# Layer 0's U, T0 and T1 weights: from every second slot in plain fp32 to every slot split into a high and a low part

## The chip, the cores and the metric

The kernel runs on the 8 cores of one Trainium2 chip. Every core runs the same program on its own 64 of the 512 tokens (with the tokens before them that the causal parts need) and reads all weights from HBM. The metric is the device time of the slowest core, in microseconds (us), as the median over runs. Two runs of the kernel before gave 697.92 and 701.23 us, median 699.57 us.

## The reference, cut to what is computed

Two layers, each of this form (biases and norms shortened), then a final norm:

```
h = rmsnorm(x, g_mix) * (1 + sc_m) + sh_m              # sh, sc, gt: six vectors from silu(c) @ w_ada
z = h @ w_in + b_in                                    # 1024 -> 8192: u, v, p, a, a_gate, gates
y_a = spatial_gating(gelu(u), gelu(v)) @ w_pa
y_b = multiscale_pool(p) @ w_pb
y_c = conformer_conv(a, a_gate) @ w_pc                 # GLU, depthwise conv of width 31, layernorm, swish
x = x + gt_m * ((g0 * y_a + g1 * y_b + g2 * y_c) @ w_out)    # g0, g1, g2 = sigmoid(gates)
h = rmsnorm(x, g_ffn) * (1 + sc_f) + sh_f
g, u = split(h @ w_ffn_in)                             # 1024 -> 2 x 2816
x = x + gt_f * ((silu(g) * u) @ w_ffn_out)
```

All data are fp32.

## The kernel before

**Blocks, units and slots.** The weights come as a fixed stream of 212 units of 1 MB (128 partitions x 2048 fp32). A block of `w_in` (512 output columns) has two units; a unit has two slots of 128x1024; a slot has two 128x512 pieces, one for each of two k-tiles. 168 units are such weights, 44 are pieces of `w_ada`, needed only for the vectors, and stand between the blocks. `BLOCKS` gives the order in each layer: G0 A0 G1 A1 V0 V1 P0 P1 U0 U1 T00 T01 T10 PA0 PA1 POOL T11 T20 PB0 PB1 T21 PC0 PC1 OUT0 OUT1, then the FFN. U are the columns of u, T0, T1 and T2 those of the three gates (T00 and T01 are the two halves of T0).

**The transfers.** SP issues the stream in order (L539) into `raw`, a ring of 10 units. Before it issues unit n it waits until TensorE has used unit n-10. So the queue of issued transfers gets shorter when TensorE is late.

**The products.** In layer 0 a token tile W has 128 tokens; G, A, V and P run for a second tile E too. There `products` (L1257 and after) works in one of two ways. A split slot has three matmuls per k-tile: high part of the activations by high part of the weights (L1275), low by high (L1276), high by low (L1277), all in the one-pass type fp32r. ScalarE makes the high part `whi` (L560, a copy that rounds), VectorE the low part `wlo` (L826, raw minus high, written over the raw slot). A direct slot has one plain fp32 matmul per k-tile on the raw weights and `h_whole` (L1267), recorded as two, and needs neither ScalarE nor VectorE. In layer 1 nearly all blocks run direct with the tile's 64 tokens on half of the array (L1265).

**Who sets the order.** `WHOLE_H` names the blocks of layer 0 whose even slots are direct; `direct`, `SPLIT`, `PLACE`, `hi_done` and `lo_done` follow from it. `whi` is a ring of 7 slots: the copy of a slot waits until TensorE has used the split slot 7 places before it. On VectorE `feed` walks the slots in order, at most 6 slots ahead of the block (`AHEAD`), and behind each slot's subtraction stand the steps of the depthwise convolution (L949, L953; `CONV_AT` spreads them over the slots up to T20, direct or not). Around them stand the layernorm of v (L1080 to L1082), the product of u (L1092), the low parts of activations (L930) and the merges (L1118). Each engine works strictly in its order.

**Three places later in layer 0.** After PB0 the mean and the variance of the convolution go from VectorE to TensorE (L1392), ScalarE and back. After OUT1 come the residual (L986, L988), the norm, the four `w_ada` units ahead of FG0 and the transposes of the FFN's input. After FO the same happens ahead of layer 1.

Of the kernel before, what the change touches and what calls it, by code (L numbers as in the profile page):

```python
# [126 lines left out]
                                          ("T20", "T21", "PC0", "PC1", "OUT0", "OUT1"), ("FO",))) for b in names}  # L127
FFN_STAGE = 5

WHOLE_H = ("U0", "U1", "T00", "T01", "T10", "T11")  # L130


AHEAD = ((3, 6, 6, 6, 2, 6), (6, 6, 6, 6, 4, 6))
# [14 lines left out]
def paired(l, b):  # L148

    return l == DEPTH - 1 and b not in BOTH_TILES  # L150


def direct(s):

    _, l, b, _ = WEIGHT_UNITS[s // 2]
    return paired(l, b) or (b in WHOLE_H and s % 2 == 0)

# [1514 lines left out]
```

## Time and profile before

| | |
|---|---|
| median of 2 runs | 699.57 us (697.92 to 701.23) |
| the profiled execution: its own time | 692.73 us |
| its span, slowest core (core 5) | 690.9 us; all cores 686.3 to 690.9 us |
| mean granted TensorE clock, core 5 | 0.945 |
| PE / DVE / ACT busy | 572.6 / 471.4 / 310.2 us |
| DMA | 226.61 MB, mean 328 GB/s |

PE is TensorE, DVE VectorE, ACT ScalarE, SP the engine that issues the transfers. In a timeline a row's first number is the start in us from the span's start, the second how long it took. Matmuls overlap, so the pace of TensorE is read from the distance of starts and not from the durations.

### The profile page before, as it was taken

Reading aid. Unit: us, or ns where it says so; the run is one execution under the profiler, and the core shown is the slowest. Engines: PE = TensorE matmul, PEld = TensorE weight load, DVE = VectorE, ACT = ScalarE, POOL = GpSimd, SP = SyncE. Lnnn points to the kernel's source line nnn. Section 1 sums busy time; section 2 is a strip of 40 time slices with the busy share of each in tenths; the row PEclk is TensorE's granted clock in tenths of the full one; section 3 lists DMA queues with packets and bytes.
Section 4 is the critical chain, followed back from the end, with each engine's and each line's share of the span. In section 5 each row is a group of like instructions: output and inputs, shape, how many; then the busy total and the mean of one; then the engine's idle time right before and its main releaser. Section 6 shows DMA issues by size and latency. Waiting matters only on the chain.

```text
span 690.9 us, 8246 instructions; the slowest of 8 cores (686.3 to 690.9 us)
## 1 busy us (share of the span) xinstructions
PE 572.6 (83%) x3050; PEld 368.7 (53%) x3050; DVE 471.4 (68%) x960; ACT 310.2 (45%) x415; POOL 0.2 (0%) x4
## 2 busy tenths in 40 slices
PE   2469999999999889758999994999988965967663
PEld 0147778765577666446888773877443412322210
DVE  4344689999999859559889686989998325221103
ACT  1125464563352768327888644775232421212100
POOL 0000000000000000000000000000000000000000
PEclk9958999999999999998999996999988999899998
DMA  8999999999999999999999999999999999999991
GB/s 234 342 324 321 341 343 346 338 325 331 309 326 342 345 343 339 325 343 344 343 345 347 346 348 344 341 328 337 346 344 338 331 342 345 342 340 336 339 341 36
DMA packets 31851, 226.61 MB, mean 328 GB/s; under 512 B 3592, under 2 KB 3720, under 8 KB 4676
## 3 DMA queue, kind: packets, MB, share of 16 engines
q1 hardware_dynamic: 31812, 226.10, 96.9%
q8 instruction: 24, 0.39, 0.2%
q14 instruction: 15, 0.12, 0.1%
HBM read 225.82 MB, written 0.26 MB: 327 GB/s over the span
## 4 chain that ended last, share of the span: by engine, by line
PE 38%; DMA 28%; DVE 27%; ACT 3%; issue 2%; SPq 1%; DVEq 0%; ACTq 0%
DMA raw<-weights_in 28%; DVE conv L953 10%; PE psum L1275 8%; DVE wlo L826 8%; PE psum L1277 7%; PE psum L1276 7%; PE psum L1265 5%; PE psum L1338 2%; PE psum L1267 2%; PE psum L1255 1%; ACT whi L560 1%; PE psum L1392 1%; PE psum L1461 1%; DVE h_whole L902 1%; DVE bn L1060 1%
## 5 line engine op out<-in xcount | busy, mean ns | idle before, releaser
L826 DVE TENSOR_TENSOR wlo<-raw,whi 128x1024 fp32r<-128x1024 f32 x184 | 216.9, 1217 | 31.4 <-ACT whi L560 30.8
L560 ACT CAST whi<-raw 128x1024 fp32r<-128x1024 f32 x184 | 185.5, 1051 | 82.1 <-DMA raw<-weights_in 62.4
L1275 PE MATMUL psum<-whi,h 128*128 128x512 f32 x256 | 108.9, 426 | 15.5 <-DVE wlo L826 13.0
L953 DVE SCALAR_TENSOR_TENSOR conv<-zc,col,conv 128x128 f32<-128x128 f32 (+1 forms) x480 | 115.6, 310 | 0.3
L1277 PE MATMUL psum<-wlo,h 128*128 128x512 f32 x256 | 102.9, 402 | 0.0
L1276 PE MATMUL psum<-whi,h 128*128 128x512 f32 x256 | 102.7, 401 | 0.0
L1338 PE MATMUL psum<-raw,cact 128*32 128x256 f32 x768 | 54.9, 418 | 27.9 <-DMA raw<-weights_in 15.3
L570 ACT COPY half<-psum 64x512 f32<-64x512 f32 x38 | 21.9, 577 | 103.3 <-PE psum L1265 99.7
L1275 PEld LDWEIGHTS psum<-whi,h 128*128 128x128 f32 x256 | 50.2, 196 | 31.1 <-issue 17.3
L1276 PEld LDWEIGHTS psum<-whi,h 128*128 128x128 f32 x256 | 50.4, 197 | 12.3 <-issue 2.2
L1265 PE MATMUL psum<-raw,h_all 128*64 128x512 f32 x176 | 42.8, 616 | 16.0 <-DMA raw<-weights_in 15.6
L1277 PEld LDWEIGHTS psum<-wlo,h 128*128 128x128 f32 x256 | 49.9, 195 | 11.3
L1338 PEld LDWEIGHTS psum<-raw,cact 128*32 128x32 f32 x768 | 22.4, 116 | 53.5 <-issue 21.7
L860 DVE TENSOR_TENSOR half<-psum,half 64x512 f32<-64x512 f32 x14 | 9.7, 695 | 48.8 <-ACT half L570 48.7
L1265 PEld LDWEIGHTS psum<-raw,h_all 128*64 128x64 f32 x176 | 12.6, 140 | 43.1 <-issue 30.5
L1265 PE MATMUL psum<-raw,h_whole 128*64 128x512 f32 x128 | 30.9, 620 | 1.5 <-DMA raw<-weights_in 1.5
L1265 PE MATMUL psum<-raw,act_all 128*64 128x512 f32 x88 | 21.3, 603 | 9.6 <-DMA raw<-weights_in 9.6
L1271 PE MATMUL psum<-whi,h_e 128*128 128x512 f32 x64 | 25.0, 390 | 0.0
L1272 PE MATMUL psum<-wlo,h_e 128*128 128x512 f32 x64 | 24.9, 389 | 0.0
L986 DVE TENSOR_TENSOR tmp_b<-psum,gt_f 128x512 f32<-128x512 f32 (+1 forms) x3 | 2.1, 693 | 31.6 <-PE psum L1265 29.5
L1267 PE MATMUL psum<-raw,h_whole 128*128 128x512 f32 x48 | 22.5, 592 | 0.0
L1255 PE MATMUL psum<-fix,tmp_a 128*128 128x128 f32 x48 | 8.4, 328 | 16.4 <-DVE tmp_a L892 14.5
(213 smaller groups left out, 698.5 us busy)
## 6 DMA issues: line engine op xcount, KB each, us to landing
raw<-weights_in SPq DMA_DIRECT2D x212, 1024.0 KB, 16.8
ws_t<-ws_in SPq DMA_DIRECT2D x2, 512.0 KB, 22.6
fix<-fixed_in SPq DMA_DIRECT2D x1, 704.0 KB, 31.5
x_w<-x_in SPq DMA_DIRECT2D x1, 512.0 KB, 13.9
col<-cols_in SPq DMA_DIRECT2D x1, 336.0 KB, 14.4
x_e<-x_in SPq DMA_DIRECT2D x1, 256.0 KB, 15.1
ws_t<-ws_in SPq DMA_DIRECT2D x1, 256.0 KB, 30.7
y_out<-tmp_a SPq DMA_DIRECT2D x2, 128.0 KB, 2.3
```

The lines of the kernel that those rows point to most:

```text
L560: nc.scalar.copy(hi_slot(s), raw_slot(s)).then_inc(*hi_done.up(s))
L570: nc.scalar.copy(blk(half, k % 2)[P - OWN:P, :], acc_bank(l, b, t)[0:OWN, :]).then_inc(*half_moved.up(l, b, t))
L826: V.tensor_tensor(lo_slot(s), raw_slot(s), hi_slot(s).bitcast(f32), ALU.subtract).then_inc(*lo_done.up(s))
L953: i = V.scalar_tensor_tensor(out=a, in0=zs, scalar=w, in1=a, op0=ALU.mult, op1=ALU.add)
L1265: return pe.matmul(to[side * OWN:(side + 1) * OWN, :], all_, w_all, start=start, stop=stop)
L1267: return pe.matmul(to, blk(h_whole, k, P), w_all, start=start, stop=stop)
L1271: pe.matmul(to, both, w_hi, start=start, stop=False)
L1272: return pe.matmul(to, both, w_lo, start=False, stop=stop)
L1275: pe.matmul(to, hi, w_hi, start=start, stop=False)
L1276: pe.matmul(to, lo, w_hi, start=False, stop=False)
L1277: return pe.matmul(to, hi, w_lo, start=False, stop=stop)
L1338: i = pe.matmul(bank(ADA_BANK)[32 * j:32 * j + 32, 0:QUARTER], c1(cact, kt).to_broadcast([P, 32]), blk(w, 4 * (kt % 2) + j, QUARTER), star ...
```

## The change

`WHOLE_H` becomes empty. It is read in one place, `direct`:

```
-WHOLE_H = ("U0", "U1", "T00", "T01", "T10", "T11")
+WHOLE_H = ()
...
 def direct(s):
     _, l, b, _ = WEIGHT_UNITS[s // 2]
     return paired(l, b) or (b in WHOLE_H and s % 2 == 0)
```

Six blocks have 24 slots; 12 of them were direct, now none is. Layer 1 and the stream of transfers stay as they are.

VectorE at the beginning of U0 (the first row of each list follows the layernorm of v's tile W; `wlo` is a slot's low part, `conv` the convolution's steps). Before:

```order
L1082 TENSOR_TENSOR v_w<-v_w,ln_gb 128x1024
L826 TENSOR_TENSOR wlo<-raw,whi 128x1024
L953 SCALAR_TENSOR_TENSOR conv<-zc,col,conv 128x128 x8
L826 TENSOR_TENSOR wlo<-raw,whi 128x1024
L953 SCALAR_TENSOR_TENSOR conv<-zc,col,conv 128x128 x8
L860 TENSOR_TENSOR p_e<-psum,half 64x512
```

Now:

```order
L1082 TENSOR_TENSOR v_w<-v_w,ln_gb 128x1024
L826 TENSOR_TENSOR wlo<-raw,whi 128x1024
L953 SCALAR_TENSOR_TENSOR conv<-zc,col,conv 128x128 x4
L826 TENSOR_TENSOR wlo<-raw,whi 128x1024
L953 SCALAR_TENSOR_TENSOR conv<-zc,col,conv 128x128 x4
L826 TENSOR_TENSOR wlo<-raw,whi 128x1024
L953 SCALAR_TENSOR_TENSOR conv<-zc,col,conv 128x128 x4
L826 TENSOR_TENSOR wlo<-raw,whi 128x1024
L953 SCALAR_TENSOR_TENSOR conv<-zc,col,conv 128x128 x4
L860 TENSOR_TENSOR p_e<-psum,half 64x512
```

The convolution's steps are as many as before; a subtraction stands ahead of each four instead of each eight.

ScalarE from the last row of `ln_gb` to T00's sigmoid (`whi` is a slot's high part), one piece of the difference:

```order
 L631 COPY ln_gb<-psum 128x512
-L560 CAST whi<-raw 128x1024 x3
+L560 CAST whi<-raw 128x1024 x4
 L688 COPY p_w<-psum 128x512
 L570 COPY half<-psum 64x512
-L560 CAST whi<-raw 128x1024 x2
+L560 CAST whi<-raw 128x1024 x4
 L688 COPY p_w<-psum 128x512
 L570 COPY half<-psum 64x512
 L580 COPY ada_part<-psum 128x256
-L560 CAST whi<-raw 128x1024 x2
+L560 CAST whi<-raw 128x1024 x4
```

The added copies stand in the same groups as the old ones, ahead of the copies of p and of the half sums.

TensorE at the beginning of U0, behind its bias row (L1292). Before:

```order
L1338 MATMUL psum<-raw,cact 32x256 x8
L1292 MATMUL psum<-brow_95,sel 128x512
L1267 MATMUL psum<-raw,h_whole 128x512 x2
L1275 MATMUL psum<-whi,h 128x512
L1276 MATMUL psum<-whi,h 128x512
L1277 MATMUL psum<-wlo,h 128x512
```

Now:

```order
L1338 MATMUL psum<-raw,cact 32x256 x8
L1292 MATMUL psum<-brow_95,sel 128x512
L1275 MATMUL psum<-whi,h 128x512
L1276 MATMUL psum<-whi,h 128x512
L1277 MATMUL psum<-wlo,h 128x512
L1275 MATMUL psum<-whi,h 128x512
L1276 MATMUL psum<-whi,h 128x512
L1277 MATMUL psum<-wlo,h 128x512
```

The direct slot's two plain fp32 matmuls have become six of the split kind, and the first of them waits for `wlo` of the block's first slot, where it waited for the transfer alone.

## Rows read from the trace of the kernel before

**Rows 1.** The page: span, busy times, the transfers' queue, chain by engine.

```profile
span 690.9 us, 8246 instructions; the slowest of 8 cores (686.3 to 690.9 us)
...
PE 572.6 (83%) x3050; PEld 368.7 (53%) x3050; DVE 471.4 (68%) x960; ACT 310.2 (45%) x415; POOL 0.2 (0%) x4
...
q1 hardware_dynamic: 31812, 226.10, 96.9%
...
PE 38%; DMA 28%; DVE 27%; ACT 3%; issue 2%; SPq 1%; DVEq 0%; ACTq 0%
```

**Rows 2.** Stretches: length, busy PE, PEld, DVE, ACT, POOL, clock, DMA share, GB/s.

```profile
88.00:112.00 24.00, 24.00 (x141) 18.33 (x140) 23.68 (x59) 12.49 (x16) 0.00 (x0) 1.00 0.99 345
...
151.00:187.00 36.00, 34.27 (x179) 20.98 (x170) 35.70 (x94) 14.05 (x17) 0.00 (x0) 1.00 0.97 318
187.00:226.00 39.00, 38.37 (x247) 27.52 (x245) 36.90 (x86) 19.19 (x31) 0.00 (x0) 1.00 1.00 334
...
300.00:413.00 113.00, 103.08 (x507) 83.47 (x508) 95.72 (x106) 79.49 (x92) 0.00 (x0) 0.97 1.00 345
413.00:540.00 127.00, 112.17 (x590) 69.34 (x590) 110.93 (x330) 60.19 (x84) 0.00 (x0) 0.91 1.00 340
```

**Rows 3.** The chain that ended last, its last wait for a transfer.

```profile
652.25 27.06 DMA raw<-weights_in
...
679.45 1.95 PE psum L1265 x8
```

**Rows 4.** TensorE's timeline in T00 (start, length, instruction).

```profile
176.20 1.88 PE L1267 MATMUL psum<-raw,h_whole 128*128 128x512 f32 x4
...
178.62 0.39 PE L1275 MATMUL psum<-whi,h 128*128 128x512 f32 x1
178.84 0.39 PE L1276 MATMUL psum<-whi,h 128*128 128x512 f32 x1
179.07 0.40 PE L1277 MATMUL psum<-wlo,h 128*128 128x512 f32 x1
```

**Rows 5.** VectorE's timeline: U1's last slot, a slot of T01, T11's last slot.

```profile
164.88 1.22 DVE L826 TENSOR_TENSOR wlo<-raw,whi 128x1024 fp32r<-128x1024 f32 x1
...
176.33 1.22 DVE L826 TENSOR_TENSOR wlo<-raw,whi 128x1024 fp32r<-128x1024 f32 x1
177.47 2.18 DVE L953 SCALAR_TENSOR_TENSOR conv<-zc,col,conv 128x128 f32<-128x128 f32 x8
...
217.36 1.22 DVE L826 TENSOR_TENSOR wlo<-raw,whi 128x1024 fp32r<-128x1024 f32 x1
```

**Rows 6.** ScalarE's timeline: copies for U1's last slot and the next.

```profile
151.96 1.99 ACT L560 CAST whi<-raw 128x1024 fp32r<-128x1024 f32 x2
```

**Rows 7.** TensorE's timeline: the same two last slots, U1 and T11.

```profile
166.15 0.49 PE L1275 MATMUL psum<-whi,h 128*128 128x512 f32 x1
...
223.74 0.47 PE L1275 MATMUL psum<-whi,h 128*128 128x512 f32 x1
```

**Rows 8.** VectorE's timeline: its first wait behind T11, one behind the variance.

```profile
227.00 1.23 DVE L826 TENSOR_TENSOR wlo<-raw,whi 128x1024 fp32r<-128x1024 f32 x1 [3.00 <-ACT whi L560]
...
250.10 1.23 DVE L826 TENSOR_TENSOR wlo<-raw,whi 128x1024 fp32r<-128x1024 f32 x1 [5.62 <-ACT whi L560]
```

**Rows 9.** Transfers issued at 150.5, 176.4, 203 and 264.5 us: KB, us to landing.

```profile
raw<-weights_in SPq DMA_DIRECT2D x1, 1024.0 KB, 6.3
...
raw<-weights_in SPq DMA_DIRECT2D x1, 1024.0 KB, 6.9
...
raw<-weights_in SPq DMA_DIRECT2D x1, 1024.0 KB, 9.4
...
raw<-weights_in SPq DMA_DIRECT2D x1, 1024.0 KB, 12.6
```

**Rows 10.** Behind OUT1: timelines of TensorE, ScalarE and VectorE.

```profile
298.72 0.39 PE L1277 MATMUL psum<-wlo,mg 128*128 128x512 f32 x1
...
299.61 1.99 ACT L560 CAST whi<-raw 128x1024 fp32r<-128x1024 f32 x2 [8.55 <-DMA raw<-weights_in]
...
300.68 1.23 DVE L826 TENSOR_TENSOR wlo<-raw,whi 128x1024 fp32r<-128x1024 f32 x1 [6.82 <-ACT whi L560]
...
306.27 0.68 DVE L986 TENSOR_TENSOR tmp_b<-psum,gt_m 128x512 f32<-128x512 f32 x1
```

**Rows 11.** Transfers issued at 318.5 and 434.4 us: KB, us to landing.

```profile
raw<-weights_in SPq DMA_DIRECT2D x1, 1024.0 KB, 12.7
...
raw<-weights_in SPq DMA_DIRECT2D x1, 1024.0 KB, 12.8
```

**Rows 12.** ScalarE's timeline ahead of layer 1's first block.

```profile
420.04 1.04 ACT L560 CAST whi<-raw 128x1024 fp32r<-128x1024 f32 x1 [1.50 <-DMA raw<-weights_in]
```

More of the change, by code:

```diff
@@ L128 @@
 FFN_STAGE = 5
-WHOLE_H = ("U0", "U1", "T00", "T01", "T10", "T11")
+WHOLE_H = ()
 AHEAD = ((3, 6, 6, 6, 2, 6), (6, 6, 6, 6, 4, 6))
```

## The prediction

> **What bounds the kernel now.** I read the page first: TensorE is busy 83% of the span, VectorE 68%, but the transfers' queue 96.9%, for 226.10 MB [rows 1]. The chain by engine looks mixed (PE 38%, DMA 28%, DVE 27%), since where a transfer is issued by a product's end the chain walks on along the engines. So I read the stretches: behind the first 100 us the DMA share is 0.97 to 1.00 in every one of them, at 345 GB/s where all is well [rows 2]. The reader should see that the stream hardly ever stops, in the stretches where TensorE and VectorE are full as in those where they idle, and that the end waits for its last unit: issued at 652.25, landed 27 us later, then eight products and the last norm [rows 3]. At 345 GB/s a unit of 1.05 MB takes 3.04 us. The kernel's time is the stream's time. An engine that is late costs only what it makes the stream lose, and it makes it lose something when a unit is issued so late that the queue of issued units runs dry.
>
> The same view shows the weak place: 151 to 187 us, the blocks U0 to T01, moved 318 GB/s at a share of 0.97, and there TensorE (34.27 of 36 us) and VectorE (35.70 of 36) are both full [rows 2].
>
> **The change part by part.**
>
> TensorE. A direct slot's four records start at 176.20; the six starts of the split slot behind it lie 0.23 us apart, the last at 179.07 [rows 4]. Two direct-plus-split pairs are thus 3.10 us long (176.20 to 179.30), of which six times 0.23 = 1.38 are the split slot and 1.72 the direct one. A split slot instead of a direct one saves 0.34 us, 12 of them 4.1 us. The trace shows so four passes of 0.43 us against six of 0.23.
>
> The Trainium skill, page "FP8 and Floating Point Precision", section "TensorE Precision Notes", says that true fp32 takes four passes through the array, high and low by high and low; by that rule leaving out the low-by-low pass would save a quarter of the 1.72 us, 0.43 us a slot and 5.2 us in all. The row's 0.34 stands in my sum.
>
> VectorE. A subtraction takes 1.22 us by its record, 1.14 by the distance to the next start (176.33 to 177.47) [rows 5]. Twelve more are 13.7 us, in a stretch where VectorE has no gap: 35.70 of 36 us, then 36.90 of 39 [rows 2]. The convolution's steps behind direct slots stay. So VectorE comes out of T11 13.7 us late.
>
> ScalarE. Twelve copies at 1.99/2 = 1.00 us are 12 us, but it is busy 14.05 of 36 us and 19.19 of 39 [rows 2], and it is far ahead: of the two copies at 151.96 the first, ended by 153.0, is that of U1's last slot, whose subtraction starts at 164.88 [rows 5, 6]. I cost them at nothing. Without that lead each would cost its 1.00 us on top.
>
> How late TensorE gets. At U1's last slot VectorE ends at 166.10 and TensorE starts at 166.15, so there is no lead, and four subtractions are new by then (the even slots of U0 and U1): 4 x 1.14 = 4.6 us late [rows 5, 7]. In T00 it is about 4.0, since the 32 mixing products stand between and two slots save 0.34 each. At T11's last slot the subtraction ends at 218.58 and TensorE starts at 223.74: 5.2 us of lead, so 13.7 - 5.2 = 8.5 us late [rows 5, 7]. Behind it VectorE idles 3.00 us at 227.00, which it won't any more, so it is 10.7 us late, and the blocks PB0 to OUT1 hang on it: first on its subtractions, then on mean and variance, behind which it waits 5.62 us for ScalarE [rows 8]. Between 8.5 and 10.7 I take the middle, 9.6 us late from PB0 to OUT1. Queued behind the late products on TensorE are the `w_ada` units and the releases for SP, and so the issues.
>
> What the stream loses. An issue is as late as TensorE, a landing isn't as long as the queue holds. The unit issued at 176.4 landed after 6.9 us; 4.0 us later it would have 2.9. The one issued at 264.5 landed after 12.6; 9.6 later it would have 3.0 [rows 9]. Both are under the 3.04 us of pure transfer. What a late unit needs at least, no row shows alone: above 3.04, and not above 6.3, the least of the stretch, landed without a gap at 150.5 [rows 9]. Near 176 us, with 6.9, the stream already lost a little (318 GB/s). I take 6.8, as near to that row as the trace allows, and get 6.8 - 2.9 = 3.9 and 6.8 - 3.0 = 3.8 us. The two don't add: once the stream is 3.9 us late every later unit has that much more queue. The bounds: with 3.04 it would be 0.1 us, and the most is the whole lag, 9.6 us, since with a stream as late as TensorE the queue is as deep as before. I take 3.8.
>
> The Trainium skill, page "DMA: Bandwidth & Descriptors", section on what a DMA costs, gives about 2 us of fixed time beside the bytes; with the row's 3.04 us this would make 5.1 us for a unit alone, an estimate, and a loss of 2.1 us. No row here shows a unit alone.
>
> Where TensorE's 9.6 us go. OUT1's last product ends near 299; ScalarE gets FG0's first unit at 299.61 after 8.55 us of waiting for it, VectorE idles 6.82 us behind that and takes OUT1 only at 306.27 [rows 10]. So 7.2 us of the lag vanish where the engines wait for the stream anyway; 2.4 are left, less than the stream's own 3.8. The same once more ahead of layer 1, where ScalarE waits for a unit until 420.04 [rows 12]. Between them the least depths are 12.7 and 12.8 us [rows 11], where engines and stream are equally late and nothing more is lost. From there the shift of 3.8 us goes to the end: 345 and 340 GB/s leave nothing to win back [rows 2].
>
> The sum: 13.7 on VectorE, minus 4.1 on TensorE (not on the path), comes out as +3.8 at the end: 692.7 + 3.8 = 696.5 us for the profiled execution. That one lies 6.8 us under the median of the runs shown, 699.6; on the median it is 703.4 us.
>
> **The rivals.**
>
> *Hidden by the queue.* A late unit needs little more than its 3.04 us, the loss is 0 to 1 us: 699.6 to 700.6. For it: 6.3 us at 150.5 without a gap [rows 9]. Against: 318 GB/s in just this stretch [rows 2].
>
> *The whole lag paid.* A shallow queue moves less, as 318 GB/s against 345 show, and it is shallow from 165 to 290 us; then the stream slips until it is as late as TensorE: +9.6, 709.2 us. Against: 187 to 226 us, with 9.4 us to landing at 203, moved 334 [rows 2, 9].
>
> *Slower by over 2%.* The ring `whi` holds 7 slots; before, direct slots took none, so it reached twice as far. If it now makes ScalarE wait for TensorE at every slot, each added slot costs copy and subtraction in series, 12 x (1.00 + 1.14) = 25.7 us, TensorE is 25.7 - 5.2 = 20.5 us late behind T11, and the unit issued at 203 with 9.4 us to landing [rows 9] leaves 20.5 - (9.4 - 6.8) = 17.9 us of it to the stream: 717.5 us. It decides where VectorE's lead over TensorE would exceed 7 slots, so that it meets the ring. Against: VectorE is the late one, and 11.9 us lie between the end of its copy and its subtraction in U1 [rows 5, 6].
>
> *Faster.* TensorE's 4.1 us count and VectorE's lead covers its part. Then the stream's loss in 151 to 187 us would shrink, at most (345 - 318)/345 x 36 = 2.8 us: 696.8. Against: TensorE waited 0 us from VectorE's end in U1 [rows 5, 7]. By the four-pass rule above TensorE would gain 5.2 us and not 4.1; the bound of 2.8 stays.
>
> **How the numbers follow.** Forecast (loss of 1 to 7 us) 0.62; hidden 0.14; whole lag 0.15; slower by the ring 0.05; faster 0.04. The predicted time is the forecast's, 703.4 us. The range takes in the hidden case down to 699.0 and most of the whole lag, to 709.0. About 2% (14 us) is what a measurement of this kernel can tell from no change: only the ring's case is beyond it, and a little for a whole lag above 10.7: slower 0.06, faster 0.02, same 0.92.
>
> **What would show it.** Right: 196 subtractions; VectorE without a gap from 150 to about 243 us; waits of TensorE for `wlo` in U0, U1 and POOL to PB0; T11 about 8.5 us later; units issued in 165 to 290 us landing after 6 to 9 us; FG0's first product about 4 us later, and the same 4 us in every later row. Wrong: if FG0's first product moves by under 1 us (hidden) or by 9 (whole lag), if VectorE waits for `whi` inside U0 to T11 (ring), or if the rate behind 300 us differs from 345 GB/s.

## The result and the profile after

The changed kernel takes 705.35 us (median of 11 runs, 700.73 to 713.37), the kernel before on the same chip 698.19 us (10 runs, 691.54 to 703.63). The ratio is 1.0117, with an interval of 1.0066 to 1.0169: by this ratio some 8.2 us slower, where 3.8 were forecast. Where a comparison below has no ratio, one die of the chip ran at a lower granted clock (0.86 to 0.90) in all runs of the kernel, and only the cores of the other die are read.

The page of after, the lines that answer to [rows 1], and the group of the subtractions:

```profile
span 703.7 us, 8330 instructions; the slowest of 8 cores (694.8 to 703.7 us)
...
PE 589.9 (84%) x3074; PEld 388.1 (55%) x3074; DVE 486.0 (69%) x972; ACT 324.7 (46%) x427; POOL 0.2 (0%) x4
...
q1 hardware_dynamic: 31812, 226.10, 95.6%
...
DVE 37%; PE 31%; DMA 24%; issue 3%; ACT 3%; SPq 1%; DVEq 0%; ACTq 0%
...
L826 DVE TENSOR_TENSOR wlo<-raw,whi 128x1024 fp32r<-128x1024 f32 x196 | 232.1, 1218 | 31.4 <-ACT whi L560 30.8
```

VectorE is 14.6 us busier (12 subtractions more), the bytes are the same, and the queue's share fell from 96.9 to 95.6%: the stream has lost something.

**One core against itself.** The slowest core was core 5 before and is core 7 now, and cores begin up to 4 us apart. Core 3 has the two programs in step: the stream's unit 38 (counted from 0, the last before the stretch) lands at 138.01 us before and at 137.94 us after. So what is later on core 3 behind that is the change. (TensorE's releases ahead of it stand 0.3 to 0.7 us earlier than before, so its lags are up to that much larger than the differences below.) Stretches of core 3, before (columns as in [rows 2]):

```profile
core 3 of [0, 1, 2, 3, 4, 5, 6, 7], span 689.9 us
...
151.00:187.00 36.00, 34.26 (x179) 21.36 (x181) 35.70 (x98) 13.95 (x16) 0.00 (x0) 1.00 0.97 321
187.00:226.00 39.00, 38.29 (x254) 27.06 (x249) 35.88 (x83) 19.35 (x31) 0.00 (x0) 1.00 1.00 336
300.00:413.00 113.00, 104.23 (x516) 83.98 (x520) 95.94 (x107) 78.85 (x91) 0.00 (x0) 0.97 1.00 335
```

and after:

```profile
core 3 of [0, 1, 2, 3, 4, 5, 6, 7], span 697.2 us
...
151.00:187.00 36.00, 30.19 (x171) 21.83 (x171) 35.70 (x81) 19.13 (x20) 0.00 (x0) 0.95 0.88 284
187.00:226.00 39.00, 35.86 (x220) 27.22 (x223) 38.93 (x87) 19.66 (x24) 0.00 (x0) 0.91 0.90 290
300.00:413.00 113.00, 103.58 (x514) 83.04 (x507) 91.00 (x102) 79.96 (x92) 0.00 (x0) 0.95 1.00 341
```

In the two stretches of U0 to T11 the rate falls from 321 and 336 GB/s to 284 and 290, and the granted clock from 1.00 to 0.95 and 0.91. Behind 300 us the queue's share is 1.00 in both. The loss lies in the 75 us where it was looked for, and its size there is (321 - 284) x 36 + (336 - 290) x 39 = 3126 GB/s x us, which is 3.1 MB, or 9 us at 345 GB/s.

Where on TensorE it comes from. Core 3 before, TensorE's timeline in U1 (start, length, instruction, idle time before it and who ended it):

```profile
161.89 0.50 PE L1275 MATMUL psum<-whi,h 128*128 128x512 f32 x1 [1.74 <-DVE wlo L826]
```

Core 3 after, TensorE's timeline in U1 and between T10 and PA0:

```profile
165.04 0.50 PE L1275 MATMUL psum<-whi,h 128*128 128x512 f32 x1 [4.20 <-DVE wlo L826]
...
166.15 0.63 PE L1275 MATMUL psum<-whi,h 128*128 128x512 f32 x1
166.57 0.63 PE L1276 MATMUL psum<-whi,h 128*128 128x512 f32 x1
...
169.02 0.39 PE L1276 MATMUL psum<-whi,h 128*128 128x512 f32 x1
169.25 0.40 PE L1277 MATMUL psum<-wlo,h 128*128 128x512 f32 x1
...
201.20 0.49 PE L1461 MATMUL psum<-fix,p_w 128*128 128x128 f32 x2 [2.18 <-DVE um L930]
...
204.72 0.78 PE L1461 MATMUL psum<-fix,p_w 128*128 128x128 f32 x2
...
206.52 1.94 PE L1338 MATMUL psum<-raw,cact 128*32 128x256 f32 x16
```

The 1.74 us wait in U1 has become 4.20, and a new one of 2.18 us stands ahead of the pooling's products (L1461), called transposes here because they leave the pooled tokens transposed. They write the bank that VectorE still reads for the low part of `um`, the gating's product (L930), and that low part stands on VectorE behind all subtractions of T00 and T01 and the next five; before its two steps began at 189.36, now at 200.47 us. Behind both waits the clock falls to its lower level, 1.2 GHz: starts lie 0.42 us apart from 166.15, 0.23 again from 169.02, and the 16 products of a `w_ada` unit take 1.94 us at 206.52, where before they took 1.07. From rows at either level: seven distances in U1 are 0.2 us longer each, 1.4 us; the transposes (5.3 us instead of 3.6), the `w_ada` unit and the next three products take some 3.4 us more. The 1.4 us in U1 don't last. The low part of U1's last slot ends on VectorE at 169.34, and the product that needs it could not have started earlier than 0.15 us before it did:

```profile
168.11 1.23 DVE L826 TENSOR_TENSOR wlo<-raw,whi 128x1024 fp32r<-128x1024 f32 x1
...
169.49 0.40 PE L1275 MATMUL psum<-whi,h 128*128 128x512 f32 x1
```

They only delay the release in between, that of unit 49, by about 1 us: it is issued 4.1 us late, where the product behind the wait starts 3.15 us late (165.04 against 161.89). Behind the transposes the 3.4 us count in full.

What the stream did with it. Core 3 before, transfers issued at 163.6, 199.1 and 202.0 us (KB, us to landing):

```profile
raw<-weights_in SPq DMA_DIRECT2D x1, 1024.0 KB, 9.3
...
raw<-weights_in SPq DMA_DIRECT2D x1, 1024.0 KB, 10.0
...
raw<-weights_in SPq DMA_DIRECT2D x1, 1024.0 KB, 9.6
```

After, the same units 49, 60 and 61, issued at 167.7, 208.5 and 212.1 us:

```profile
raw<-weights_in SPq DMA_DIRECT2D x1, 1024.0 KB, 5.9
...
raw<-weights_in SPq DMA_DIRECT2D x1, 1024.0 KB, 4.8
...
raw<-weights_in SPq DMA_DIRECT2D x1, 1024.0 KB, 6.2
```

Unit 49 is issued 4.1 us late, unit 60 9.4 us late, unit 61 10.1. Landings worked out from these: 0.7 us late at unit 49, 2.3 at unit 59, 4.2 at unit 60, 6.6 at 61, 8.3 at 63, 8.5 at 66. In the medians over the cores it is the same: unit 49 is issued 4.2 us late and unit 60 9.5, unit 56 lands 4.2 us late and unit 66 9.2. So the stream slipped in two steps until it was nearly as late as TensorE, and stayed there: the chain of waits of core 3 before ends with

```profile
651.05 27.23 DMA raw<-weights_in
678.42 1.95 PE psum L1265 x8
```

and after with

```profile
657.28 28.34 DMA raw<-weights_in
685.75 1.95 PE psum L1265 x8
```

7.3 us later. Over the eight cores I take one measure from here on, the **segment**: from the landing of unit 38 to that of unit 66. Before it is 88.3 us in the median (86.8 to 89.7), after 97.4 (96.7 to 99.0): +9.1 us, and the ranges don't meet. The segments around it are as before within 0.6 us (units 8 to 38: 97.9 and 98.5; 66 to 99: 102.3 and 102.6; 136 to 211: 231.7 and 231.3), but for two cores, of which below.

### The profile page after: what moved, and what is told of

It reads as the page before. It is cut to its first block, busy times and chain, and to the rows that moved or that the text cites. A ratio compares the mean times of both kernels' runs of the same rounds, so it can differ in the third digit from the quotient of the medians.

```text
span 703.7 us, 8330 instructions; the slowest of 8 cores (694.8 to 703.7 us)
## 1 busy us (share of the span) xinstructions
PE 589.9 (84%) x3074; PEld 388.1 (55%) x3074; DVE 486.0 (69%) x972; ACT 324.7 (46%) x427; POOL 0.2 (0%) x4
## 3 DMA queue, kind: packets, MB, share of 16 engines
q1 hardware_dynamic: 31812, 226.10, 95.6%
## 4 chain that ended last, share of the span: by engine, by line
DVE 37%; PE 31%; DMA 24%; issue 3%; ACT 3%; SPq 1%; DVEq 0%; ACTq 0%
DMA raw<-weights_in 24%; DVE conv L953 14%; DVE wlo L826 13%; PE psum L1275 7%; PE psum L1276 7%; PE psum L1277 7%; PE psum L1265 5%; PE psum L1255 1%; PE psum L1338 1%; PE psum L1392 1%; ACT whi L560 1%; DVE bn L881 1%; DVE x_w L988 1%; DVE u L1092 1%; DVE h_whole L902 1%
## 5 line engine op out<-in xcount | busy, mean ns | idle before, releaser
L826 DVE TENSOR_TENSOR wlo<-raw,whi 128x1024 fp32r<-128x1024 f32 x196 | 232.1, 1218 | 31.4 <-ACT whi L560 30.8
L560 ACT CAST whi<-raw 128x1024 fp32r<-128x1024 f32 x196 | 199.7, 1051 | 97.0 <-PE psum L1277 52.8
L1275 PE MATMUL psum<-whi,h 128*128 128x512 f32 x280 | 118.8, 424 | 20.6 <-DVE wlo L826 18.5
L1277 PE MATMUL psum<-wlo,h 128*128 128x512 f32 x280 | 116.1, 415 | 0.0
L1276 PE MATMUL psum<-whi,h 128*128 128x512 f32 x280 | 115.9, 414 | 0.0
L1275 PEld LDWEIGHTS psum<-whi,h 128*128 128x128 f32 x280 | 57.3, 204 | 37.7 <-issue 18.0
L1338 PE MATMUL psum<-raw,cact 128*32 128x256 f32 x768 | 57.5, 433 | 22.5 <-DMA raw<-weights_in 11.5
L570 ACT COPY half<-psum 64x512 f32<-64x512 f32 x38 | 21.9, 577 | 99.2 <-PE psum L1265 95.6
L1277 PEld LDWEIGHTS psum<-wlo,h 128*128 128x128 f32 x280 | 57.0, 203 | 12.5
L1276 PEld LDWEIGHTS psum<-whi,h 128*128 128x128 f32 x280 | 57.4, 205 | 11.4
L1265 PEld LDWEIGHTS psum<-raw,act_all 128*64 128x64 f32 x88 | 5.9, 136 | 25.8 <-issue 13.2
L1275 PE MATMUL psum<-whi,ff 128*128 128x512 f32 x44 | 19.5, 442 | 0.7 <-DVE wlo L826 0.7
```

The source lines that it names most:

```text
L560: nc.scalar.copy(hi_slot(s), raw_slot(s)).then_inc(*hi_done.up(s))
L570: nc.scalar.copy(blk(half, k % 2)[P - OWN:P, :], acc_bank(l, b, t)[0:OWN, :]).then_inc(*half_moved.up(l, b, t))
L826: V.tensor_tensor(lo_slot(s), raw_slot(s), hi_slot(s).bitcast(f32), ALU.subtract).then_inc(*lo_done.up(s))
L1265: return pe.matmul(to[side * OWN:(side + 1) * OWN, :], all_, w_all, start=start, stop=stop)
L1275: pe.matmul(to, hi, w_hi, start=start, stop=False)
L1276: pe.matmul(to, lo, w_hi, start=False, stop=False)
```

## The experiments

**Which half.** `u_split` splits U0 and U1 alone, `t_split` the four T blocks alone.

```
 u_split                                          t_split
-WHOLE_H = ()                                    -WHOLE_H = ()
+WHOLE_H = ("T00", "T01", "T10", "T11")          +WHOLE_H = ("U0", "U1")
```

> Only U0 and U1 wholly split (4 slots more), T0 and T1 as before. Theory (the transfer stream loses what TensorE is late, and TensorE is late in two places: at U1 behind the subtractions, and at the pool transposes behind T10, which wait for um's low part on VectorE): 4 subtractions of 1.14 us make TensorE 4 to 5 us late at U1's end, and that lag stays until T11, so about 4 us, +0.5% (a third to a half of the whole change). Rival (only the second place counts): under 1 us. Rival (the four passes against six on TensorE count): 1.4 us faster.

> Only T00, T01, T10 and T11 wholly split (8 slots more), U0 and U1 as before. Theory: no lag at U1; in T00 to T10 six subtractions, 6.8 us, against a lead of some 5 to 7 us that VectorE has there, then the wait for um's low part, which stands behind the subtractions: 2 to 5 us at the pool transposes, +0.3 to +0.7%. Rival (VectorE's total load counts and nothing else): 8/12 of the whole, +5.5 us, +0.8%. The two halves together should give the whole change, +8 us, if their losses are of one kind.

Measured: `u_split` 701.18 us against 691.61, ratio 1.0109 (1.0047 to 1.0171), segment 93.3 us (+5.0). `t_split` 704.38, ratio 1.0103 (1.0032 to 1.0175), segment 93.2 (+4.9). The two losses add up to a little over the 9.1 (5.0 + 4.9 = 9.9). Both whole times are longer than was expected. The medians over the cores of how long units 49 and 60 take from issue to landing tell why:

| | unit 49 | unit 60 | segment |
|---|---|---|---|
| before | 9.0 us | 9.1 us | 88.3 us |
| u_split | 5.2 | 8.6 | 93.3 |
| t_split | 8.8 | 5.1 | 93.2 |
| after | 5.2 | 5.0 | 97.4 |

Each half makes its own unit late. In `u_split` the wait in U1 is there and none ahead of the transposes; in `t_split` it is the other way round. TensorE on core 3 of `u_split`, then of `t_split`:

```profile
165.37 0.68 PE L1275 MATMUL psum<-whi,h 128*128 128x512 f32 x1 [4.21 <-DVE wlo L826]
```

```profile
162.86 0.50 PE L1275 MATMUL psum<-whi,h 128*128 128x512 f32 x1 [1.76 <-DVE wlo L826]
...
197.88 0.49 PE L1461 MATMUL psum<-fix,p_w 128*128 128x128 f32 x2 [2.18 <-DVE um L930]
```

The whole times don't add up like this (1.0109 and 1.0103 against 1.0117): in both profiled runs a few cores ran at a granted clock near 0.87 and were some 10 us longer than the others.

**VectorE alone.** The kernel before, with an unread reduction of 1024 columns on VectorE at each of the 12 direct slots; ScalarE and TensorE keep their work.

```
                                         ALU.subtract).then_inc(*lo_done.up(s))
+                    elif not paired(*WEIGHT_UNITS[s // 2][1:3]):
+                        V.tensor_reduce(spare[:, :], x[W][:, :], mybir.AxisListType.X, ALU.add)
                     conv(s)
```

> The kernel before, with one added instruction of VectorE at each of the 12 direct slots of layer 0, a sum over 1024 columns that nobody reads, in the place where the subtraction would stand. No added copy on ScalarE, no change on TensorE, the ring of high parts as before. Theory (VectorE's time alone is the cause): as slow as the whole change or 1 to 3 us more, since TensorE's saving of 0.34 us a slot is missing: +1.1 to +1.6%. Rival (copies on ScalarE, the ring of 7 high parts or the loss of the plain fp32 products is the cause): no change, within 0.3%.

Measured: 704.1 us against 691.61, ratio 1.0139 (1.0085 to 1.0193), segment 97.4 us, the same +9.1 as the whole change. One reduction takes what a subtraction takes, and TensorE waits at the same two places (and 0.97 us more at 156.49, in U0). VectorE and TensorE on core 3 of this kernel:

```profile
166.02 1.21 DVE L830 TENSOR_REDUCE spare<-x_w 128x1 f32<-128x1024 f32 x1
```

```profile
165.13 0.50 PE L1278 MATMUL psum<-whi,h 128*128 128x512 f32 x1 [3.83 <-DVE wlo L827]
...
201.22 0.49 PE L1464 MATMUL psum<-fix,p_w 128*128 128x128 f32 x2 [1.88 <-DVE um L933]
```

So VectorE's 12 x 1.14 us are enough for the whole loss. What TensorE saves in the real change shows only in waits 0.3 to 0.4 us longer (4.20, 2.18): it reaches them sooner.

**ScalarE alone.** The kernel before, with three small unread copies on ScalarE at each direct slot. Each took 0.24 us, so together they are 8.8 us over the 12 slots, where the change adds 12.

```
                     if direct(s):
+                        if not paired(*WEIGHT_UNITS[s // 2][1:3]):
+                            for k in range(3):
...
+                                nc.scalar.copy(spare[:, :], x[W][:, 64 * k:64 * k + 64]).then_inc(spare_done, 1)
```

> The kernel before with three added small copies on ScalarE, about 1 us together, at each of the 12 direct slots of layer 0, in the place where the slot's high part would be copied. Theory (VectorE alone): no change, within 0.3%. Rival (ScalarE's copies make the high parts late): +0.5% or more, with waits of VectorE for ScalarE between 150 and 226 us.

Measured: 705.58 us against 706.67, ratio 0.9986 (0.9951 to 1.0021). Segment 89.9 us; that chip moves the whole stream a little slower (units 8 to 38 in 100.1 us, where the chip of the first comparison took 97.9). TensorE's wait in U1 is 1.75 us on core 5. So ScalarE's time costs nothing. These copies don't wait for the ring of seven high parts; the ring is answered by the changed kernel itself, where a copy of core 3 waited 5.75 us for TensorE (until 167.72) and VectorE still found every high part ready.

On cores 2 and 3 of this execution the granted clock was 0.90 from 151 to 187 us and 0.81 from 187 to 226, with the work and the waits of the other six. Their segments are 93.5 and 91.9 us, those of the other six 87.4 to 90.5 (median 88.9). So a lower clock in this stretch costs the stream 3 us and more by itself, and 88.9 is the fairer base for the kernels of this chip that ran it at 1.00.

**VectorE relieved.** The changed kernel without the convolution's steps behind the 12 newly split slots (11 groups of four; that part of the computation is left out).

```
-                    conv(s)
+                    if not newly_split(s):
+                        conv(s)
```

> The changed kernel (all slots split) without the steps of the depthwise convolution behind the 12 newly split slots: 11 groups of four instructions, 11 x 1.05 = 11.6 us of VectorE's time, are left out of what is computed. Theory (VectorE's time alone): as fast as the kernel before within 0.3%, or up to 0.5% faster, since TensorE has saved 4.1 us in the same stretch. Rival (ScalarE, ring or TensorE): still about +1%.

Measured: 695.55 us against 691.61, ratio 1.0052 (1.0016 to 1.0088), segment 91.2 (+2.9). Two thirds of the loss are gone, with all twelve splits in place; the expectation had been at most 0.3%. TensorE's wait in U1 on core 3:

```profile
162.49 0.50 PE L1281 MATMUL psum<-whi,h 128*128 128x512 f32 x1 [2.87 <-DVE wlo L831]
```

It is 2.87 us, between 1.74 and 4.20, and there is none ahead of the transposes. The product behind the wait starts only 0.6 us later than before (3.15 us in the changed kernel), since three groups of four are gone ahead of it against three subtractions; the wait is longer because TensorE, with split slots, gets there sooner. The rest of the loss arises at units 49 to 54, which are issued up to 2.8 us late. A part of it goes with the clock: on five cores it fell behind this wait (0.95 from 151 to 187 us) and their segments are 91.1 to 91.8 us, on cores 3, 4 and 6 it stayed at 1.00 and theirs are 88.7 to 90.4. What makes up the remainder is not shown.

**The clock.** The changed kernel, with 16 unread matmuls in U1's wait (into T00's bank) and 10 ahead of the transposes (into PA0's), so that TensorE doesn't idle.

```
-                w_in(l, "U1", (W,))
+                w_in(l, "U1", (W,), between={0: lambda: keep_busy("T00", 16)} if l == 0 else {})
...
                 w_in(l, "T10", (W,))
+                if l == 0:
+                    keep_busy("PA0", 10)
```

> The changed kernel with matmuls that nobody reads in TensorE's two longest waits: 16 (3.7 us) inside U1 behind its first slot, and 10 (2.3 us) between T10 and the pool transposes, so that TensorE doesn't idle there. In the changed kernel the granted clock is at the lower level for about 3 us behind the first wait and 6 us behind the second, and the matmuls start 0.43 us apart there instead of 0.23. Theory (VectorE's lateness and, on top, the clock behind the waits): the clock stays at 1.00 from 151 to 226 us, TensorE wins back 3 to 5 us and the whole is 3 to 4 us faster than the changed kernel, +0.5 to +0.8% against before. Rival (VectorE alone; it sets the pace whatever the clock): as the changed kernel, +1.2%. If the fillers cost time themselves: over +1.2%.

Measured: 710.57 us against 706.67, ratio 1.0055 (1.0024 to 1.0086), segment 93.5 us, which is +3.6 over the 89.9 of `act_only` on the same chip and +4.6 over its six cores at full clock. Stretches of core 3:

```profile
151.00:187.00 36.00, 32.80 (x187) 23.79 (x187) 35.70 (x82) 19.17 (x20) 0.00 (x0) 1.00 0.88 296
187.00:226.00 39.00, 37.84 (x250) 28.43 (x250) 38.93 (x86) 20.38 (x25) 0.00 (x0) 1.00 0.99 310
```

The clock stays at 1.00, and about half of the loss goes away although the subtractions come no earlier. So the fall of the clock behind the waits is a part of the price, beside the waits. (The changed kernel itself wasn't run on that chip; its +9.1 is from the first one, so the share is rough, here and in the next experiment.)

The cores of one execution show it too, without such a comparison. In `t_split` all have the same wait of 2.17 or 2.18 us ahead of the transposes. Stretches of core 2, where the clock fell behind it, and of core 5, where it didn't:

```profile
187.00:226.00 39.00, 36.36 (x220) 27.94 (x219) 38.90 (x87) 17.40 (x20) 0.00 (x0) 0.91 0.87 301
...
187.00:226.00 39.00, 35.18 (x226) 26.59 (x226) 38.90 (x86) 18.75 (x25) 0.00 (x0) 1.00 0.97 327
```

Core 5's segment is 89.8 us, those of the seven others 92.0 to 95.3. In `vec_only` core 0 alone kept 1.00 there, behind a wait of 1.82 us: 91.7 us, the others 96.5 to 100.0. By these two cores most of the second half of the loss comes by the clock.

**The second wait.** The changed kernel, with the low part of `um` earlier on VectorE. The expectation says four slots; by the trace it is three: five subtractions stand between the product of u and it, where eight did.

```
                 for b in ("T00", "T01"):
-                    feed_block(l, b)
+                    feed_block(l, b) if (l, b) != (0, "T01") else feed(FIRST[l, "T10"] + 2)
```

> The changed kernel with the low part of um moved 4 slots up in VectorE's order (behind T10's second slot instead of PA0's first). Theory: the pool transposes wait 2.2 us for it in the changed kernel, and the clock drop behind that wait costs about 3 us more; both go, T10's last two slots come 1.3 us later: 2 to 4 us faster than the changed kernel, +0.6 to +0.9% against before. Rival (VectorE's total alone): no change against the changed kernel, +1.2%.

Measured: 710.62 us against 706.67, ratio 1.0059 (1.0027 to 1.0091), segment 93.1 (+3.2 over `act_only`, +4.2 over its six cores at full clock). TensorE on core 3:

```profile
166.71 0.79 PE L1275 MATMUL psum<-whi,h 128*128 128x512 f32 x1 [4.17 <-DVE wlo L826]
...
198.14 0.47 PE L1275 MATMUL psum<-whi,h 128*128 128x512 f32 x1 [1.12 <-DVE wlo L826]
...
202.99 0.47 PE L1461 MATMUL psum<-fix,p_w 128*128 128x128 f32 x2
...
203.43 0.47 PE L1461 MATMUL psum<-fix,p_w 128*128 128x128 f32 x2
```

and its stretch:

```profile
187.00:226.00 39.00, 35.34 (x238) 26.18 (x237) 38.93 (x86) 21.98 (x26) 0.00 (x0) 1.00 0.99 326
```

The wait ahead of the transposes is gone (1.12 us of it reappear ahead of a product of T10), two pairs start 0.44 us apart instead of 0.85 (203.87 to 204.72 in the changed kernel), the clock is 1.00 and the rate 326 instead of 290 GB/s. A single order on VectorE gave back about half of the loss, under the same reserve.

**Both together.** The same order with the 16 unread matmuls in U1.

> The changed kernel with both mends of its waits: um's low part 4 slots earlier on VectorE, and 16 matmuls that nobody reads in U1's wait, so that neither the wait for um nor a clock drop is left. Theory (three parts: VectorE's 13.7 us less TensorE's lead; um's place; the clock behind the waits): the first part alone is left, the 3.8 us of the prediction's sum or less, so 0 to 4 us, 0 to +0.55% against before, and 1 to 3 us better than either mend alone (+0.55% and +0.59%). Rival (the two mends cure the same thing): as either alone.

> The same kernel as warm_um once more, since one die of that chip ran at a lower clock (0.86 to 0.88) in all its runs and no comparison came out. As there: with um's low part early and the fillers in U1's wait what is left is the first part alone, 0 to +0.55% against before; the rival (both mends cure the same thing) +0.55 to +0.6%.

Measured: the first comparison gave no ratio (703.51 us against 701.72); the segments of its die with the higher clock are 93.8 to 95.1 us. In the second, 704.06 us against 692.84, ratio 1.0147 (1.0097 to 1.0196), segment 93.1 (+4.8 over the first chip's 88.3; the chip moves units 8 to 38 in 97.9 as well). The two mends don't add: what either gives alone, both give together, as the rival had it. The clock is at 1.00 on all cores from 151 to 226 us, unit 60 is issued 6.1 us late in the median instead of 9.5, and what is left, 4.8 us, is what VectorE's lateness costs without the fall of the clock. The whole time, +1.47%, is worse than with either mend and than was expected, and the cores say why. Stretch from 350 to 413 us, the FFN of layer 0, on core 0 and then on core 5 of the same execution:

```profile
core 0 of [0, 1, 2, 3, 4, 5, 6, 7], span 694.9 us
...
350.00:413.00 63.00, 61.87 (x283) 50.60 (x282) 52.82 (x54) 48.20 (x55) 0.00 (x0) 1.00 1.00 341
...
core 5 of [0, 1, 2, 3, 4, 5, 6, 7], span 701.4 us
...
350.00:413.00 63.00, 62.27 (x248) 51.37 (x247) 46.57 (x48) 45.07 (x51) 0.00 (x0) 0.81 0.98 327
```

Cores 4 and 5 had a mean clock of 0.88 and spans of 701.1 and 701.4 us, the six others 690.2 to 695.4.

**The depth of the ring.** The kernel before with one buffer less for transfers: `RAW` 9 instead of 10.

```
-RAW = 10
+RAW = 9
```

> The kernel before with 9 units in the ring of raw weights instead of 10, so that every unit is issued one unit (3.05 us) later, while no engine has more work. Theory (what counts is how long ahead a unit is issued; from 145 to 195 us the kernel before has units that land 6 to 10 us after their issue, and a unit alone takes 4.8 us): the stream loses 2 to 5 us between 140 and 230 us and nothing elsewhere but at the beginning: +0.3 to +1%. Rival (a shallow queue is no cause, VectorE's load slows the transfers or the engines in another way): no change.

Measured: 712.08 us against 706.67, ratio 1.0063 (1.0026 to 1.0099), segment 92.4 (+2.5 over `act_only`; on the six cores that ran the stretch at full clock in both, 91.9 against 88.9). The mean time from issue to landing of units 40 to 65 is 9.4 us instead of 10.3 (medians over the cores). No engine has more to do here; a shallower queue alone costs time.

**The other direction.** `u_direct` is the kernel before with all slots of U0 and U1 direct, `front12` has all slots of U0, U1 and T00 direct and splits the rest, as many direct slots as before but earlier.

```
 u_direct
-    return paired(l, b) or (b in WHOLE_H and s % 2 == 0)
+    return paired(l, b) or b in ("U0", "U1") or (b in WHOLE_H and s % 2 == 0)
```

> The kernel before with the odd slots of U0 and U1 direct too: 16 direct slots instead of 12. VectorE has four subtractions less (4.6 us), TensorE 4 x 0.34 = 1.4 us more. Theory (the stream loses what TensorE is late, and TensorE waits for VectorE at U1): the stream of the kernel before lost up to 2.8 us between 151 and 187 us, of which 1 to 2.5 come back: 0.1 to 0.4% faster. Rival (TensorE is the bound there now): 1 to 2 us slower.

> The kernel before with its 12 direct slots put first: all slots of U0, U1 and T00 direct, T01, T10 and T11 wholly split. Every engine has the same work as before; only the place differs. Theory (place counts: TensorE's lag at U1 is avoided, T10's is made): VectorE is 4.6 us and more ahead at U1 and 2.3 us more at T00, which its splits in T01 to T11 take back; within 0.3%, perhaps 1 us faster. Rival (only the even spread keeps the engines in step): 0.4% or more slower.

Measured: 704.83 and 704.88 us against 701.72, without a ratio. On the die with the higher clock the segments are 89.2 to 91.2 and 88.5 to 91.2 us, the spans 687.4 to 689.9 and 685.2 to 689.9: no gain over the 88.3 of before shows, and none is excluded. Whether another choice of direct slots beats the kernel before stays open. Of the versions that were compared with a ratio none does.

## Why the prediction was right and wrong

- **TensorE saves 4.1 us, off the path:** right. The saving came out only as longer waits. The "four passes of 0.43 us" are a misreading: they are four records, two for each of the slot's two fp32 products, so one product takes 0.86 us. The 1.72 us of the slot and the 0.34 us saved stand.
- **VectorE 12 x 1.14 = 13.7 us later, without a gap:** right. It has no gap from 150 to 251 us, its wait of [rows 8] at 227.00 is gone, and on core 3 the convolution's merge (L1152) starts at 252.50 instead of 242.23: 10.3 us later, where 10.7 were named.
- **ScalarE free:** right, by `act_only`.
- **TensorE 4.6 us late in U1, 4.0 in T00, 8.5 to 10.7 behind T11:** right in size. `w_ada` units and transposes that stand at 170.71, 178.36, 194.40, 197.97 and 225.04 us before stand at 175.00, 181.90, 201.20, 206.52 and 234.35 after: 4.3, 3.5, 6.8, 8.6 and 9.3 us late. But the lag is 10.1 us already at 204.97 (215.05), behind T10 and not behind T11. I hadn't seen the step ahead of the transposes, since I read only whose subtraction a product needs and not which bank it writes; and I hadn't counted the lower clock behind the waits (3.4 us at the transposes, and 1 us for unit 49 alone).
- **What the stream loses, 3.8 us: this is the step that failed.** It measured 8.5 us on core 3 and 9.1 in the median. First, I took the lag of 9.6 to unit 264.5 us, which had 12.6 us of queue; the unit that met it was the one issued at 199.1 us, with 10.0. Second, the price was a single floor of 6.8 us with the full rate behind it. The floor was too high: unit 60 landed 4.8 us after its issue. But the rate behind a late unit isn't the full one: units 60 to 64 of core 3 land 5.3, 4.9, 4.0, 3.3 and 3.8 us apart, together 6.1 us more than five times 3.04. Third, I let the two losses overlap ("the two don't add"); `u_split` and `t_split` show that they add, since the second lag comes on top of the first. The rival "the whole lag paid", given 0.15 and priced at +9.6, had the mechanism: the stream slips until it is as late as TensorE. That it had the size as well is partly luck, since its lag had neither the bank nor the clock in it.
- **The bank and the clock, put at nothing:** the other part of the miss. With both taken out (`warm_um_again`) the loss is 4.8 us, 1.0 above the forecast's 3.8, where the whole change lost 9.1, 5.3 above it. So some 4.3 of these 5.3 us hang on the two terms, and the errors in pricing the stream partly cancelled: the floor was too high, the rate behind it too good. The two kernels ran on different chips, so the split is rough.
- **7.2 us of lag vanish behind OUT1:** wrong, for the same reason. ScalarE's wait for the first FFN unit on core 3 was 8.74 us before (8.55 on core 5, [rows 10]) and is 7.57 after, since both sides are late almost alike. ScalarE's timeline on core 3 after:

```profile
306.13 1.99 ACT L560 CAST whi<-raw 128x1024 fp32r<-128x1024 f32 x2 [7.57 <-DMA raw<-weights_in]
```

The copy starts 7.3 us later than before (298.87), close to the 9 that I had named as the mark of the whole lag, and not to the 4 of the forecast.
- **Nothing more lost behind 300 us:** right on six cores. Cores 6 and 7 lost 6 to 7 us more between units 115 and 136, at a granted clock of 0.78 (core 7, 300 to 413 us). They set the profiled execution's span of 703.7 us; the others end at 694.8 to 699.3.
- **The ring rival:** excluded. VectorE never waits for `whi` inside U0 to T11, on any core.

The Trainium skill's page "DMA: Bandwidth & Descriptors", section "Anatomy of one DMA — SWDGE (gpsimd) path", puts a fixed 2.0 us beside the bytes' own time, for transfers that gpsimd issues; with the measured 3.04 us that makes an estimate of 5.1 for a unit alone. SP issues the units here. Unit 60 of core 3 was alone, issued at 208.5 us when unit 59 had landed at 208.0, and its 4.8 us agree well enough. The estimate of the loss by it, 2.1 us, is off by four times all the same, because a floor prices the late unit alone and not those behind it.

The measured 8.2 us, by the interval 4.6 to 11.8, leave out the 3.8 of the forecast and hold the 9.6 of the rival; on the 699.57 us of the prediction they make 707.8 us, inside its range of 699.0 to 709.0. That the measured time, 705.35 us, lies within 2 us of the predicted 703.4 is partly luck: the kernel before came out at 698.19 us instead of 699.57, which hides 1.4 us of the miss. The stream's own 9.1 us are the firm part, on every core; the pairs of cores with a low clock in the FFN come on top in some runs, and whether the change makes them more frequent was not tested.

## What to carry to other kernels

Where a stream of transfers bounds the kernel, price a lag by the queue's depth unit by unit: list for each unit what it has from issue to landing, subtract the lag there, and expect the rate to fall well before the queue is empty. For each wait that grows, look also at which PSUM bank the next product writes and who still reads it, and add what the clock takes behind the wait. Moving one low part three slots forward on the full engine gave back about half of the loss; the place of an operation can matter as much as the count.

## What the runs showed of the hardware

- **The rate falls with the depth of the queue, gradually.** Distance between landings against the time from issue to landing, for units 40 to 65 on all cores of six kernels (before, after, `u_split`, `t_split`, `vec_only`, `conv_out`), worked out from the landings: under 5.5 us 4.24 us (64 units), 5.5 to 6.5 us 3.91 (136), 6.5 to 7.5 us 3.54 (144), 7.5 to 9 us 3.12 (273), 9 to 13 us 3.2 (610), over 13 us 3.03 (21). A unit takes 3.04 at the full rate, so the loss begins near 7.5 us, two and a half units.
- **TensorE's clock fell behind waits of 2.18 and 4.20 us** on core 3 of the changed kernel, to 1.2 GHz, and came back 3 us later in U1, 7 us later at the transposes. It fell neither behind the 1.74 us in U1 before nor where unread matmuls filled the waits. The length of the wait alone doesn't settle it: with the same wait some cores of an execution kept 2.4 GHz and others not (2.18 us, core 5 of `t_split` against the seven others; 2.84 to 2.88 us, cores 3, 4 and 6 of `conv_out` against cores 0, 1, 2 and 5). The Trainium skill's page "TensorE: Matmul & The Clock Gate", section "Part 1: The HAM clock gate", says that the gate lets through either half or all of the pulses; behind these waits the starts 0.42 and 0.23 us apart agree, while the pairs of the next point run at neither.
- **Pairs of cores run the FFN of layer 0 at a lower clock in some executions**: 0.78 to 0.83 from 300 to 413 us in the profiles of the changed kernel, `u_split`, `t_split`, `vec_only`, `act_only`, `warm`, `um_early` and both mends together, while other cores of the same execution have 0.94 to 0.97. Products start a steady 0.26 us apart there (core 7 of the changed kernel) instead of 0.23. Such pairs are up to 10 us longer. `act_only` has TensorE's and VectorE's work of the kernel before, so the change isn't needed for it. In that stretch TensorE is full (62.27 of 63 us on core 5 above), so there the clock does reach the stream. That is why whole times here spread by more than the effect, and why the segment told more than they did.
